# A hybrid attention/recurrence encoder layer on eight cores: another order of the first loads and products, a third buffer for four weight units, and one-partition transposes for the norm's root

## The diff under test

1. Start: the first 256 columns of both first K units are loaded ahead of x and cut by themselves (`k_first`); the rest of the two units is loaded after the second and the third block of x. The products of block 0 and 1 are made for K0 and K1 in turn. The first half of the first V tile goes ahead of the product that sums the squares (`first`, `tokens`).
2. `xroot` and `memnorm`: nine and two float32 products with a column of the identity become transposes of one partition.
3. The four MV units use three raw buffers in place of two.
4. `sample` moves one slot later.
5. Cross-attention: the three transposes stand around and behind `hg_end`, the sample values come before the second pair of heads, the second pair goes to PSUM bank 3, and the first product of MO begins with two heads.
6. MLP: the root of the norm is applied by VectorE between ReLU and square (the exponential's scale is -0.5 in place of -1), so the last residual is one addition per block, not a product and an addition.
7. The last norm and its stores go in groups of 2, 3 and 3 blocks, not 4, 2 and 2.

The diff, cut to its core (the body of `tokens` was inline in `group` before; its removed copy is left out):

```diff
         return RAWS_CUT
+    if UNITS[u][0] == "MV":
+        return (RAWS_CUT, 1, 0, RAWS_CUT)[UNITS[u][1]]
     return (0, 1, 0, RAWS_CUT, 1)[CUT[u]] if CUT[u] < 5 else (CUT[u] + 1) % RAWS_CUT
...
-LAST_ROWS = (slice(0, 4), slice(4, 6), slice(6, 8))
+LAST_ROWS = (slice(0, 2), slice(2, 5), slice(5, 8))
 LAST_PART = {"MV": 1, "V": MT, "I": MT, "K": 2, "F": 2}
...
     def group(*x):
...
-    steps.append(("warm",))
+    steps += [("warm",), ("k_first", 0), ("k_first", 1)]
+    for kb in range(2):
+        steps += [("xsplit", kb), ("second", kb)]
     cut("K", 0)
-    steps += [("xsplit", 0), ("xsplit", 1), ("k1_first",)]
-    cut("K", 1)
-    steps += [("second", 0), ("second", 1)]
     for kb in range(2, KB):
         steps.append(("xsplit", kb))
+        if kb == 2:
+            cut("K", 1)
         if kb == KB - 2:
...
         steps += [("second", kb), ("xsq", kb - 2)]
+    cut("V", 1)
     steps += [("xsq", KB - 2), ("xsq", KB - 1)]
-    cut("V", 1)
     cut("V", 2)
...
     cut("V", 3)
-    steps.append(("xnorm",))
+    steps += [("first", "V", 0, 0), ("xnorm",)]
     for t in range(MT + 1):
...
     sb_slot(4, ("F", 0, 1), ("turn", 3, 0), ("cut", "F", 2), *parted(("turn", 3, 1), "F", 0, 2))
-    sb_slot(5, ("QH", 0, 0), ("av", 1), *both(4), ("hg_soft", 0), ("F", 1, 0), ("hg_log", 0), ("sample",))
-    sb_slot(6, ("F", 1, 1), ("turn", 5, 0), ("cut", "F", 3), *parted(("turn", 5, 1), "F", 1, 2))
+    sb_slot(5, ("QH", 0, 0), ("av", 1), *both(4), ("hg_soft", 0), ("F", 1, 0), ("hg_log", 0))
+    sb_slot(6, ("F", 1, 1), ("turn", 5, 0), ("cut", "F", 3), *parted(("turn", 5, 1), "F", 1, 2), ("sample",))
     sb_slot(7, ("QH", 1, 0), ("av", 2), *both(6), ("hg_key", 0), ("F", 2, 0), ("hg_soft", 1), ("hg_log", 1))
...
 IN_PARTS = 2
-K1_FIRST = 2 * P
+K_FIRST = 2 * P
 GROUP = {x[1]: n for n, x in enumerate(s for s in STEPS if s[0] == "group")}
...
                       [("t0", [2 * O], F32), ("t1", [2 * O], F32), ("gap6", [OW], F32), ("sqc", [KB, O], F32),
-                       ("gap11", [2 * OW + OWP + HEADS * NQ + HEADS * P], F32), ("Rc", [O], F32), ("yt", [2, O], F32)])
+                       ("gap11", [2 * OW + OWP + HEADS * NQ + HEADS * P], F32), ("Rc", [O], F32)])
         QO, CU, KO, DD, QL, KL, AA, AS, SS = (t_o[x] for x in ("QO", "CU", "KO", "DD", "QL", "KL", "AA", "AS", "SS"))
         sv, sk, Rm = (t_o[x] for x in ("sv", "sk", "Rm"))
-        t_relu, sqc, Rc, yt = [t_o["t0"], t_o["t1"]], t_o["sqc"], t_o["Rc"], t_o["yt"]
+        t_relu, sqc, Rc = [t_o["t0"], t_o["t1"]], t_o["sqc"], t_o["Rc"]
...
         def to_cut(u):
-            return slice(K1_FIRST if u == UNIT["K", 1] else 0, UW)
+            return slice(K_FIRST if u in FIRST_TWO else 0, UW)
         def cut_hi_unit(act, u):
...
                 sp.wait_ge(*unit_used(before))
-            sp.dma_start(raw[raw_of(u)][:], a["w"][u]).then_inc(landed[raw_of(u)], 16)
+            c = to_cut(u)
+            sp.dma_start(raw[raw_of(u)][:, c], a["w"][u][:, c]).then_inc(landed[raw_of(u)], 16)
...
         def _(sp):
             sp.dma_start(gains[:], a["gains"]).then_inc(S["landed_gains"], 16)
-            load_unit(sp, UNIT["K", 0])
+            for i, u in enumerate(FIRST_TWO):
+                sp.dma_start(raw[raw_of(u)][:, 0:K_FIRST], a["w"][u][:, 0:K_FIRST]).then_inc(S[f"kf_in{i}"], 16)
             for kb in range(KB):
                 sp.dma_start(xs[:, kb, :], a["xT"][kb]).then_inc(x_in[kb], 16)
-                if kb == 1:
-                    load_unit(sp, UNIT["K", 1])
+                if kb in (1, 2):
+                    load_unit(sp, FIRST_TWO[kb - 1])
                 if kb == 4:
...
             for q in range(FFB // 2):
-                pool.wait_ge(S["f1_t"], q + 1)
+                pool.wait_ge(S["f1_s"], q + 1)
                 pool.tensor_tensor(u_ff[:, 2 * q:2 * q + 2, :], blocks(t_relu[q % 2][:], 2), blocks(t_relu[q % 2][:], 2),
...
             def first(*x):
-                pe.wait_ge(S["proj_out"], GROUP[x] - 1)
+                if GROUP[x] >= 2:
+                    pe.wait_ge(S["proj_out"], GROUP[x] - 1)
+                if x[0] == "V":
+                    tokens(x, range(KB // 2))
+                    return
                 if x[2] == 0:
...
                 features(x, range(KB // 2))
+            def tokens(x, blocks_):
+                what, i, part = x
+                bank = out_of(x)
+                x_, at, m = (HM, part * P, P) if what == "MV" else (H, part * P, P if part < MT else NQ)
+                for kb in blocks_:
+                    width = MEMW // 2 if what == "MV" else SBW
+                    held = UW // width
+                    v = units_of(x)[kb // held]
+                    w_h, w_l = w_hi[SLOT[v]], w_lo[SLOT[v]]
+                    if kb % held == 0 and part == 0:
+                        wait_cut(pe, v)
+                    cols = slice(kb % held * width, (kb % held + 1) * width)
+                    if m == NQ:
+                        if kb == 0:
+                            pe.wait_ge(S["packed"], SAMPLE_TILES.index(x) + 1)
+                        parts = [(HS[:, kb, :, :].rearrange("p n c -> p (n c)"), w_h), (HS[:, kb, 0, :], w_l)]
+                        for n, (x16, w) in enumerate(parts if kb == 0 else parts[::-1]):
+                            last = pe.matmul(PS[0:x16.shape[-1], bank, :], x16, w[:, cols],
+                                             start=kb == n == 0, stop=kb == KB - 1 and n == 1)
+                        continue
+                    hi, lo = x_[:, kb, 0, at:at + m], x_[:, kb, 1, at:at + m]
+                    out = PS[0:m, bank, 0:width]
+                    pe.matmul(out, hi, w_h[:, cols], start=kb == 0, stop=False)
+                    pe.matmul(out, hi, w_l[:, cols], start=False, stop=False)
+                    last = pe.matmul(out, lo, w_h[:, cols], start=False, stop=kb == KB - 1)
+                return last
             def features(x, blocks_):
...
                 elif what in ("MV", "V", "I"):
...
+                    last = tokens(x, range(KB // 2 if ("first", *x) in STEPS else 0, KB))
                 elif what in ("Q", "QH", "G"):
...
             def xsplit(kb):
...
                 if kb == 0:
+                    pe.wait_ge(S["kf_lo"], 1)
+                elif kb == K_FIRST // P:
                     wait_cut(pe, UNIT["K", 0])
...
             def second(kb):
...
                 if kb == 0:
-                    pe.wait_ge(S["k1_lo"], 1)
-                elif kb == K1_FIRST // P:
+                    pe.wait_ge(S["kf_lo"], 2)
+                elif kb == K_FIRST // P:
                     wait_cut(pe, UNIT["K", 1])
...
                     m = P if t < MT else NQ
-                    last = pe.matmul(PS[0:m, 2, t:t + 1], Rx[:, t * P:t * P + m], ident[:, 0:1], start=True, stop=True)
+                    last = pe.transpose(PS[0:m, 2, t:t + 1], Rx[0:1, t * P:t * P + m], ident[0:1, 0:1])
                 last.then_inc(S["x_rt"], 1)
...
             def memroot():
...
             def memnorm():
...
                 for t in range(2):
-                    last = pe.matmul(PS[:, 7, t:t + 1], Rm[:, t * P:(t + 1) * P], ident[:, 0:1], start=True, stop=True)
+                    last = pe.transpose(PS[:, 7, t:t + 1], Rm[0:1, t * P:(t + 1) * P], ident[0:1, 0:1])
                 last.then_inc(S["m_rt"], 1)
...
             def z(j):
...
                         w = cpT[:, h, t * P:(t + 1) * P] if b < 2 else cpT[:, HEADS, t * P + 32 * h:t * P + 32 * h + NQ]
-                        out = PS[:, 4, h * P:(h + 1) * P] if b < 2 else PS[:, 2, h * NQ:(h + 1) * NQ]
+                        out = PS[:, 4 - b, h * P:(h + 1) * P] if b < 2 else PS[:, 2, h * NQ:(h + 1) * NQ]
                         last = pe.matmul(out, (mv if b < 2 else cmv)[:, t, h * P:(h + 1) * P], w, start=t == 0, stop=t == 1)
-                if b:
-                    last.then_inc(S["cr_av"], 1)
+                last.then_inc(S["cr_av"], 1)
...
             last.then_inc(S["cr_z"], 1)
-            hg_end()
-            for b in range(3):
+            def cross_turn(b):
                 bank, at = cross_place(b)
...
                 last.then_inc(S["cr_tr"], 1)
-                if b == 0:
-                    cross_values(0)
+            cross_turn(0)
+            hg_end()
+            cross_turn(1)
+            cross_turn(2)
+            cross_values(0)
+            cross_values(2)
             cross_values(1)
-            cross_values(2)
             for c in range(KB):
-                pe.wait_ge(S["cr_o"], 2)
                 if c == 0:
+                    pe.wait_ge(S["cr_o"], 2)
                     pe.wait_ge(S["hg_send"], 2)
...
                     pe.wait_ge(S["mo_x"], c - 2)
-                own_product(PS[:, 1 + c % 3, 0:O], UNIT["MO", c // 2],
-                            range(c % 2 * HEADS, c % 2 * HEADS + HEADS), om).then_inc(S["mo_done"], 1)
+                out, first = PS[:, 1 + c % 3, 0:O], c % 2 * HEADS
+                if c == 0:
```

(56 more changed lines are left out.)

## The program it belongs to

```python
h = rmsnorm(x, norm_mix)
q_sb, k_sb, v_sb, q_hg, f_hg, i_hg, g_hg = split(h @ w_in)       # 1024 x (3*512 + 4*512)
o_sb = rmsnorm(stick_breaking(q_sb, k_sb, v_sb), sb_gain)        # 8 heads x 64
log_f = logaddexp(log(lb), log1p(-lb) + log_sigmoid(f_hg)); k_hg = (1 - lb) * sigmoid(-f_hg)
o_hg, state = hgrn2_chunked(q_hg, k_hg, i_hg, log_f, state)      # 4 heads x 128
o_hg = rmsnorm(o_hg, hg_gain) * silu(g_hg)
x = x + concat(o_sb, o_hg) @ w_out
mk, mv = rmsnorm(mem, norm_mem_kv) @ w_mk, ... @ w_mv            # 256 memory tokens
x = x + softmax((rmsnorm(x, norm_mem_q) @ w_mq) @ mk.T / sqrt(128)) @ mv @ w_mo
x = x + square(relu(rmsnorm(x, norm_ffn) @ w_ffn1)) @ w_ffn2     # 1024 -> 4096 -> 1024
y = rmsnorm(x, norm_final)
```

## Where the time went without the edit

| | before |
|---|---|
| median of 2 runs | 508.05 us (507.73 to 508.37) |
| profiled execution: its time | 507.65 us |
| span of its slowest core | 505.6 us (cores: 498.0 to 505.6 us) |
| TensorE matmul busy | 491.0 us (97%), 3304 instructions |
| VectorE, ScalarE, GpSimd busy | 181.0 us, 181.0 us, 67.2 us |
| chain that ended last | PE 86%, DVE 6%, DMA 3%, ACT 3% |
| moved by DMA | 73.19 MB, mean 145 GB/s |

### Profiler output for the unedited kernel

The page is one execution under the profiler, slowest core; times in us unless marked ns, Lnnn a source line. Parts: engine busy times, 40 slices in busy tenths (PEclk is TensorE's granted clock), DMA queues, the critical chain, the costliest instruction groups (busy, mean ns, idle before and its releaser), DMA issues.

```text
span 505.6 us, 7786 instructions; the slowest of 8 cores (498.0 to 505.6 us)
## 1 busy us (share of the span) xinstructions
PE 491.0 (97%) x3304; PEld 455.0 (90%) x3304; DVE 181.0 (36%) x276; ACT 181.0 (36%) x327; POOL 67.2 (13%) x98
## 2 busy tenths in 40 slices
PE   7999999999999999999999989998999999999994
PEld 7998888789899899888889979987999999999994
DVE  3893000386589864744633652133100000000001
ACT  4782111657668664443333452223400000000001
POOL 0003000121202124001212112101211111100000
PEclk9999999999999999999999999888888888999998
DMA  7936201031220221610113469998777677688101
GB/s 213 312 116 201 109 18 41 25 99 44 90 84 1 83 85 43 207 43 2 41 43 92 125 176 304 342 310 324 215 221 226 217 224 229 231 274 278 55 1 47
DMA packets 21234, 73.19 MB, mean 145 GB/s; under 512 B 2496, under 2 KB 3584, under 8 KB 21200
## 3 DMA queue, kind: packets, MB, share of 16 engines
q1 hardware_dynamic: 19216, 65.98, 40.8%
q0 software_dynamic: 1984, 6.72, 4.4%
HBM read 69.90 MB, written 2.75 MB: 144 GB/s over the span
## 4 chain that ended last, share of the span: by engine, by line
PE 86%; DVE 6%; DMA 3%; ACT 3%; issue 1%; SPq 0%; DVEq 0%; ACTq 0%
PE PS L691 39%; PE PS L742 6%; PE PS L744 6%; PE PS L743 6%; PE PS L678 6%; PE PS L679 5%; PE PS L680 5%; DMA sbuf_raw<-w 2%; DMA sbuf_xs<-xT 2%; PE PS L737 1%; PE PS L913 1%; PE PS L925 1%; PE PS L824 1%; PE PS L842 1%; DVE sbuf_E L1430 1%
## 5 line engine op out<-in xcount | busy, mean ns | idle before, releaser
L691 PE MATMUL PS<-sbuf_hc,sbuf_raw 128*128 128x144 f32 x572 | 85.4, 322 | 0.0
L691 PEld LDWEIGHTS PS<-sbuf_hc,sbuf_raw 128*128 128x128 f32 x572 | 84.9, 222 | 0.3 <-ACT sbuf_hc L1108 0.3
L678 PE MATMUL PS<-sbuf_H,sbuf_w_hi 128*128 128x352 f32 (+1 forms) x192 | 64.0, 334 | 2.2 <-DVE sbuf_H L1382 2.2
L691 PE MATMUL PS<-sbuf_u,sbuf_raw 128*128 128x144 f32 x512 | 63.0, 286 | 0.0
L691 PEld LDWEIGHTS PS<-sbuf_u,sbuf_raw 128*128 128x128 f32 x512 | 62.9, 190 | 0.0
L679 PE MATMUL PS<-sbuf_H,sbuf_w_hi 128*128 128x352 f32 (+1 forms) x192 | 62.4, 325 | 0.0
L680 PE MATMUL PS<-sbuf_H,sbuf_w_lo 128*128 128x352 f32 (+1 forms) x192 | 62.3, 325 | 0.0
L1613 DVE TENSOR_TENSOR sbuf_yt<-PS,sbuf_Rc 128x144 f32<-128x144 f32 x8 | 2.5, 307 | 134.6 <-PE PS L691 134.6
L678 PEld LDWEIGHTS PS<-sbuf_H,sbuf_w_hi 128*128 128x128 f32 x192 | 36.7, 191 | 5.9 <-issue 4.6
L463 DVE TENSOR_TENSOR sbuf_w_lo<-sbuf_raw,sbuf_w_hi 128x1024 fp32r<-128x1024 f32 (+1 forms) x19 | 22.8, 1207 | 43.4 <-ACT sbuf_w_hi L456 43.3
L679 PEld LDWEIGHTS PS<-sbuf_H,sbuf_w_hi 128*128 128x128 f32 x192 | 36.8, 192 | 0.0
(11 more groups left out here) (262 smaller groups left out, 812.5 us busy)
## 6 DMA issues: line engine op xcount, KB each, us to landing
sbuf_raw<-w SPq DMA_DIRECT2D x116, 512.0 KB, 4.7
sbuf_xs<-xT SPq DMA_DIRECT2D x8, 520.0 KB, 11.9
sbuf_xm<-memT POOLq DMA_DIRECT2D x1, 1024.0 KB, 9.4
sbuf_h_own<-xT POOLq DMA_DIRECT2D x1, 576.0 KB, 6.4
sbuf_sk<-sk POOLq DMA_DIRECT2D x1, 512.0 KB, 7.3
sbuf_sv<-sv POOLq DMA_DIRECT2D x1, 512.0 KB, 8.7
sbuf_otok<-lvl POOLq DMA_DIRECT2D x1, 512.0 KB, 9.3
sbuf_cmk<-mkC POOLq DMA_DIRECT2D x1, 512.0 KB, 10.8
```

Of the source, the lines that this page charges most:

```text
L678: pe.matmul(out, w[0], x[0], start=first, stop=False)
L691: last = pe.matmul(out, raw[raw_of(u)][:, b * P:(b + 1) * P], x[:, first + n, :], start=first + n == 0, stop=first + n == (of or len(block ...
```

## Forecast, written ahead of the run

The prediction took TensorE, busy 97% of the span, to bound the kernel. Gains at the start, root, MV, cross-attention and tail summed to 6.6 us, so 501.5 us, range 498.5 to 504.8.

## Timing with the edit

Run time went down by 1.1%.

The kernel after takes 503.95 us (median of all executions, 502.28 us the fastest) against 508.59 us before (median, 507.73 us the fastest). The ratio is 0.9893, 95% interval 0.9878 to 0.9908, which is 5.4 us less.

A forecast was written before the change was run, and what follows sets the result against it.

The forecast's parts named there:

- Cross-attention: Cross-attention stage: TensorE waits of 1.2 us and smaller ones filled by the recurrence's products and MO's early start; 1.1 us gained.
- Start: Kernel start: 256 KB of weights ahead of x, not 512 KB, 1.2 us sooner; with fewer slow records 1.9 us gained.
- Root turned: Root: 18 records in 1.97 us become nine transposes, probably 1.0 us; with the memory's root 1.1 us gained.
- MV: Memory values: TensorE stands 2.3 us for the fourth unit; a third buffer sends its load one cut sooner; 2.0 us gained.
- Tail: Behind the last product: one VectorE pass of 0.31 us fewer, first store about 0.3 us sooner; 0.5 us gained.
- The lower clock in the MLP as the strongest way to the other side: MLP: less idleness might bring the granted clock 5 points lower over 150 us, losing 8 us, time 509 us.

## Looking back

### Why the forecast of the time held, and which of its terms did not

The forecast was 501.5 us (498.5 to 504.8) from a sum of 6.6 us; the measured ratio gives 5.4 us less than before, near 503 us. The way and the size are right. But in the profiled pair two of the terms, the start and the cross-attention, are wrong by about 2 us each, in opposite directions, and that they nearly cancel is luck.

The main cause of the measured gain is that TensorE, which is busy 97% of the span, lost idle gaps and the half-clock stretches behind some of them (a few microseconds at the lower level, 1.2 GHz), in two places: in the cross-attention, and where it waits for the memory values (the MV units). In the profiled pair, in the mean of the eight cores, 3.0 of 6.1 us come from the stage from the query products to the MLP's first (31.5 to 28.5 us), 1.5 us from the root's transposes, 1.2 us from the stage with the MV units and 0.7 us from the end; the start gives back 0.2 us. At full clock, each alone in the kernel before, the new cross-attention shortens the mean span by 1.9 us, the third MV buffer by 2.3 us, the start by 0.4 us and the transposes by 0.3 us; the tail brings 0.6 us and the whole change 5.8 us.

- **Cross-attention, forecast 1.1 us: right mechanism, too small.** The sum took 1.1 us of the waits' length and nothing for the clock behind them. With this part alone, on a chip at full clock, the stage lost 1.8 us on every core and the kernel took 0.9933 (0.9906 to 0.9960) of before. On the first chip the stage lost 3.0 us, which comes apart so: 1.6 to 1.9 us of waits, seen on the three cores where neither kernel has a half-clock stretch in this stage; about 0.7 us of the mean because the gaps before the MO products were followed by a half-clock stretch on four of eight cores (0.67 over 4 us on one of them) and are not any more; and about 0.5 us of chance, because two cores passed the stage without the level of 0.81. A half-clock stretch costs 1.5 us, as one core of a kernel shows beside its seven fellows.
- **Start, forecast 1.9 us: wrong.** The step held that 256 KB less ahead of x bring it 1.2 us sooner. The first product comes at 10.18 us in the mean of the cores against 9.86 us, and with the start alone at 10.2 us. The first block of x is issued 0.45 us later, because two loads of weights stand ahead of it in place of one (2.11 against 1.66 us), and lands 6.6 us after its issue in place of 6.7 us, both in the mean of eight cores: 8.74 us against 8.38 us. So what was taken out ahead of it did not shorten its way. The rate in the sum was wrong too: 213 GB/s is the mean of a first slice that moves 41 GB/s until 4.5 us and 309 GB/s after it, with a DMA share of 1.00. The new 128 KB loads took 5.7 us (median) to land. The stretch with records of 0.5 us behind the first products, which the forecast wanted to shorten, was on one core of eight before and is on one after. That the transfers share the engines is how I read these rows; no run tested it by itself.
- **Root turned, forecast 1.1 us: right for the stream, but it does not reach the end by itself.** 18 records in 1.97 us became nine in 0.68 us, and with the memory's two the stream is 1.5 us shorter. Alone the transposes gave a ratio of 0.9972 (0.9944 to 1.0000) and a mean span only 0.3 us shorter, and in its profile TensorE waits longer for the memory values (2.4 us in the mean, against 1.8 and 2.2 us in two kernels with the old root). The sum took this term and the next as independent, and they are not.
- **MV, forecast 2.0 us: right in mechanism; its price depends on the rest.** Alone, the third buffer took away the wait and the half-clock stretch behind it; the kernel took 0.9935 of before (0.9907 to 0.9963), and the mean span fell by 2.3 us. Taken out of the whole change it costs 2.9 us (486.8 against 483.9 us). But the stage as such is only 1.2 us shorter in the whole change, since TensorE arrives there sooner than the units are cut: three cores wait 1.5 to 1.9 us for a cut there that they did not wait for before, and one of them drops to half clock behind it.
- **Tail, forecast 0.5 us: right.** 0.7 us in the profile, 0.6 us alone; the added VectorE pass in the MLP hides, no wait for it is seen.
- **The lower clock in the MLP as the strongest way to the other side: did not happen.** The clock granted over the whole span is 0.949 on cores 4 to 7 before and 0.950 after (median), and the MLP with the last norm is 0.7 us shorter. The level of 0.81 is there in both kernels. The Trainium skill tells of a limiter at 13/16 of the clock in "TensorE: Matmul & The Clock Gate" (Seeing it yourself), once three cores of a die run dense products. The trace agrees with the level, 0.81. It does not agree with the condition: on the second chip all eight cores run the same products, and in the profiled executions none shows the level. The measurement decides, and what sets the level off is open here.

One more thing lies between the parts and the result: the end is set by the slowest core. In the profiled pair the mean core gained 6.1 us, the slowest 5.1 us (505.6 to 500.5 us).

### What to carry to other kernels

Price a wait of the engine that sets the time by its length and by the clock behind it: look at the granted clock of the few microseconds after each gap, on every core. When several gaps stand in a row, an early gain lengthens the next wait that hangs on a load, so add the parts only after asking what each of them arrives at sooner: here eleven shorter transposes were worth 1.6 us in the stream and 0.3 us at the end until the third buffer was there. And do not count a transfer as sooner because it stands ahead in the order of issue; read from the trace when such loads land.

### What was not expected of the hardware

Gaps of 0.7, 0.4 and 0.3 us one soon after the other were followed by a half-clock stretch on four of eight cores. A single wait of 2.3 us was followed by one at 0.57 over 4 us, and a wait of 3.0 us on another core by none, in the same execution of the same kernel. The cost was 1.5 us where it could be told apart, about as much as the three gaps themselves. And the same kernel before takes 508 us on the first chip and 489.9 us (median of the executions at full clock) on the second, where the level of 0.81 does not appear in the profiled executions.
